# Weight casts in short rows dealt out with the input tiles, and value loads on GpSimd's queue

## The chip, the cores and the metric

The kernel runs on all 8 cores of one Trainium2 chip, each with its own program and data; no core waits for another by a semaphore. A core has five engines with in-order instruction queues: PE (TensorE, matrix products), DVE (VectorE), ACT (ScalarE), POOL (GpSimd) and SP (SyncE, which here only issues transfers). A transfer (DMA) is issued from an engine's queue and carried out by 16 DMA engines that all queues of the core share. Transfers issued by SP stand in the profile as queue q1, those issued by POOL as q0. A transfer that changes the data type (f32 to bf16, a "cast") is issued by POOL.

The metric is device microseconds of the slowest core: 3292.41 us is the median of three runs shown (3288.11 to 3644.07).

## The reference

One layer over a prompt (4 sequences of 8192 tokens, width 1024) and 32 short samples against a cache of 2048 tokens. Cut to what matters here:

```python
xn = rmsnorm(x, norm_mix_g)
proj = xn @ w_in                       # q latent, kv latent, rotary key, rg_x, rg_gate
q = einsum(rmsnorm(c_q, q_norm_g), w_uq);  c_kv = rmsnorm(c_kv_raw, kv_norm_g)
o_mla = attention(q, c_kv, k_rope)     # 8 heads, block-causal, chunk 64
h = linear_scan(a, u, h0)              # RG-LRU: conv, two gates, recurrence over time
o_rg = h * gelu(rg_gate)
x = x + concat([o_mla, o_rg]) @ w_out
up = rmsnorm(x, norm_ffn_g) @ w_ffn_up # 2 * 2816 columns
x = x + (gelu(conv3(up)[:, :2816]) * conv3(up)[:, 2816:]) @ w_ffn_down
y = rmsnorm(x, final_norm_g)
```

All weights and inputs are f32; the kernel multiplies in bf16.

## The kernel before, in words

Two cores share one sequence. Each goes through all 8192 tokens in 64 tiles of 128 tokens, four tiles to a block, 16 blocks, to make keys, values and the recurrence. Every second block is its own (slots k = 0 to 7): for these 512 tokens it also makes queries, attention over everything so far, the output projection ("o"), the up projection in 22 pairs of 128 columns ("u") and the down projection ("d").

The code is a set of generators, one per stage and engine: X (tiles `XT` loaded, normed, transposed), K (keys `kn_s`, `kr2_s` and values `vs_s` written to DRAM), Q, R (recurrence), S, V and O (attention), F, T, G and H (projections and the ConvFFN), D and E (samples and tail), C and W (constants, weights). Each `yield` gives a priority. A planner inside the kernel (`plan`) runs them once against estimated durations and fixes, per engine, one order of instructions; the chip then runs these five orders, held together by semaphores. A change of a generator on one engine can so move instructions on all of them.

What is needed for the rest:

- **Weights.** `W_IN`, `W_UQX`, `W_UKP`, `W_UV`, `W_RGA`, `W_RGI` are cast straight into SBUF. The others are cast once from f32 in DRAM to bf16 in DRAM (`wrgx_s`, `wrgg_s`, `wout_s`, `wup_s`, `wdn_s`) and loaded from there again and again: by R through three buffers `WR`, by F through five buffers `WF`, both issued by SP.
- **Casts** (`C_gp` L521 and L522, `W_gp` L569, L575 and L579). `wrgx_s` and `wrgg_s` are one transfer each, `wout_s` two, `wup_s` 22, `wdn_s` two. A `wup_s` cast waits for the one four before it; nothing else holds them but the planner's order.
- **Attention** goes by chunks of 1024 keys, 288 in all (`ACH`). For each, SP issues `KX` in two transfers (L1524, L1527) and `VS` (L1533), three buffers of each; a `VS` load waits until the AV products of the chunk three before it are done.
- **POOL** also computes: the small row statistics `STS` (L606, L763, L1124, L1724 and the power behind each), copies, and one product `ACB` (L1903) per up pair.

The loads of the input tiles wait for the tile two before them, so that a late tile holds all that is made of it.

## Time and profile before

| | |
|---|---|
| runs shown | 3288.11, 3292.41, 3644.07 us, median 3292.41 |
| profiled execution | 3297.51 us, span of its slowest core (7) 3296.5 us |
| cores | spans 3278.2 to 3296.5 us, granted clock 0.932 to 0.946 |
| PE | 2700.4 us busy, 82% |
| ACT, DVE, POOL | 66%, 60%, 20% |
| q1 (issued by SP) | 361,232 packets, 554.06 MB, 60.4% of the 16 engines |
| q0 (issued by POOL) | 10,720 packets, 28.94 MB, 6.9% of the 16 engines |

The bytes of a queue are counted as written, so that a cast of 1 MB f32 stands with 0.5 MB. "Share" is the time that packets took, summed and divided by 16 engines times the stretch. A transfer's time to landing runs from its issue to its last semaphore increment. In the chain of waits every piece is what the next one waited for; a piece named after a DMA is the time from its issue to its landing, and "another core or an unknown queue" is a landing that the chain could not name.

### The profile page before, as it was taken

Reading aid. Unit: us, or ns where it says so; the run is one execution under the profiler, and the core shown is the slowest. Engines: PE = TensorE matmul, PEld = TensorE weight load, DVE = VectorE, ACT = ScalarE, POOL = GpSimd, SP = SyncE. Lnnn points to the kernel's source line nnn. Section 1 sums busy time; section 2 is a strip of 40 time slices with the busy share of each in tenths; the row PEclk is TensorE's granted clock in tenths of the full one; section 3 lists DMA queues with packets and bytes.
Section 4 is the critical chain, followed back from the end, with each engine's and each line's share of the span. In section 5 each row is a group of like instructions: output and inputs, shape, how many; then the busy total and the mean of one; then the engine's idle time right before and its main releaser. Section 6 shows DMA issues by size and latency. Waiting matters only on the chain.

```text
span 3296.5 us, 54285 instructions; the slowest of 8 cores (3278.2 to 3296.5 us)
## 1 busy us (share of the span) xinstructions
PE 2700.4 (82%) x13804; PEld 1243.1 (38%) x13804; DVE 1975.2 (60%) x3203; ACT 2167.3 (66%) x3204; POOL 675.8 (20%) x1303
## 2 busy tenths in 40 slices
PE   1455278889898989898999999999998899995675
PEld 1222133434433434344444444444443344442332
DVE  1356378975796588547865586456653356513892
ACT  1245266766775778578777888688976778862441
POOL 2122123322231123012211122021210112100331
PEclk9878689999999999999999999999999999997898
DMA  9478855558846775678458955776567776675556
GB/s 152 93 149 148 124 148 150 151 160 229 223 147 183 220 213 150 185 220 219 143 169 219 257 150 165 213 226 182 152 168 174 216 177 158 169 213 176 153 160 211
DMA packets 372249, 586.47 MB, mean 178 GB/s; under 512 B 117280, under 2 KB 141664, under 8 KB 371088
## 3 DMA queue, kind: packets, MB, share of 16 engines
q1 hardware_dynamic: 361232, 554.06, 60.4%
q0 software_dynamic: 10720, 28.94, 6.9%
q8 instruction: 127, 2.08, 0.3%
q14 instruction: 170, 1.39, 0.2%
HBM read 546.69 MB, written 86.59 MB: 192 GB/s over the span
## 4 chain that ended last, share of the span: by engine, by line
PE 55%; DMA 11%; ACT 9%; issue 9%; DVE 8%; another core or an unknown queue 3%; POOL 2%; SPq 2%; DVEq 0%; ACTq 0%; POOLq 0%
PE PSA L1815 13%; PE PSA L1834 8%; PE PSA L1612 6%; PE PSA L1613 5%; PE PSA L1545 5%; PE PSA L1546 5%; ACT PT L1556 3%; PE PSA L1460 3%; DMA WF<-wout_s 2%; PE PSA L1793 2%; DMA XT<-xp 2%; PE PSA L962 1%; DMA WF<-wdn_s 1%; DMA y<-XM 1%
## 5 line engine op out<-in xcount | busy, mean ns | idle before, releaser
L1556 ACT ACTIVATE PT<-PSA 128x1024 bf16<-128x1024 f32 (+2 forms) x1152 | 1103.7, 990 | 336.8 <-PE PSA L1546 300.6
L1815 PE MATMUL PSA<-XN2T,WF 128*128 128x512 bf16 x2816 | 677.4, 387 | 42.4 <-ACT RA L2132 23.4
L1612 PE MATMUL PSA<-PT,VS 128*128 128x512 bf16 (+1 forms) x1152 | 434.1, 378 | 96.1 <-ACT PT L1556 78.2
L1545 PE MATMUL PSA<-QT,KX 128*128 128x512 bf16 (+1 forms) x1152 | 434.0, 378 | 43.9 <-ACT PT L1556 39.1
L1546 PE MATMUL PSA<-QT,KX 128*128 128x512 bf16 (+2 forms) x1152 | 429.0, 373 | 0.0
L1613 PE MATMUL PSA<-PT,VS 128*128 128x512 bf16 (+2 forms) x1152 | 427.0, 372 | 0.0
L1815 PEld LDWEIGHTS PSA<-XN2T,WF 128*128 128x128 bf16 x2816 | 273.8, 99 | 391.0 <-issue 93.3
L1903 POOL TENSOR_TENSOR ACB<-ACB,ACA 128x512 f32<-128x512 f32 x176 | 247.5, 1406 | 675.8 <-DVE ACB L1880 675.7
L1834 PE MATMUL PSA<-WF,HT 128*128 128x512 bf16 x1408 | 342.6, 382 | 39.1 <-DMA WF<-wdn_s 34.5
L1612 PEld LDWEIGHTS PSA<-PT,VS 128*128 128x128 bf16 x1152 | 112.8, 98 | 290.2 <-issue 205.3
L1834 PEld LDWEIGHTS PSA<-WF,HT 128*128 128x128 bf16 x1408 | 135.9, 98 | 206.9 <-issue 58.3
L1545 PEld LDWEIGHTS PSA<-QT,KX 128*128 128x128 bf16 x1152 | 113.1, 98 | 195.2 <-issue 82.9
L1859 ACT ACTIVATE ACB<-PSA,CST 128x512 f32<-128x512 f32 x176 | 136.7, 777 | 60.7 <-PE PSA L1815 57.0
L1859 ACT ACTIVATE ACA<-PSA,CST 128x512 f32<-128x512 f32 x176 | 136.9, 778 | 55.0 <-PE PSA L1815 47.8
L1875 DVE SCALAR_TENSOR_TENSOR ACA<-PSA,CST,ACA 128x511 f32<-128x511 f32 x176 | 130.8, 743 | 54.5 <-ACT ACA L1859 52.4
L1875 DVE SCALAR_TENSOR_TENSOR ACB<-PSA,CST,ACB 128x511 f32<-128x511 f32 x176 | 130.6, 742 | 45.2 <-ACT ACB L1859 41.8
L1370 DVE SCALAR_TENSOR_TENSOR XC<-RX,CST,XC 128x512 f32<-128x512 f32 (+1 forms) x204 | 151.3, 742 | 9.4
L1546 PEld LDWEIGHTS PSA<-QT,KX 128*128 128x128 bf16 x1152 | 113.2, 98 | 114.4 <-issue 4.4
L1460 PE MATMUL PSA<-XNT,WR 128*128 128x512 bf16 x512 | 134.5, 408 | 25.7 <-DMA WR<-wrgx_s 12.9
L1920 DVE SCALAR_TENSOR_TENSOR HT<-GF,ACB 128x512 bf16<-128x512 f32 x176 | 120.3, 683 | 49.2 <-POOL ACB L1903 27.5
L1613 PEld LDWEIGHTS PSA<-PT,VS 128*128 128x128 bf16 x1152 | 113.2, 98 | 86.5 <-issue 3.9
L597 ACT ACTIVATE XNP<-XT 128x1024 bf16<-128x1024 f32 x64 | 67.8, 1059 | 113.0 <-DMA XT<-xp 88.7
(288 smaller groups left out, 4132.9 us busy)
## 6 DMA issues: line engine op xcount, KB each, us to landing
WF<-wup_s SPq DMA_DIRECT2D x352, 256.0 KB, 2.9
WF<-wdn_s SPq DMA_DIRECT2D x352, 256.0 KB, 4.3
VS<-vs_s SPq DMA_DIRECT2D x288, 256.0 KB, 4.4
KX<-kn_s SPq DMA_DIRECT2D x288, 128.0 KB, 3.8
KX<-kr_s SPq DMA_DIRECT2D x288, 128.0 KB, 4.0
XT<-xp SPq DMA_DIRECT2D x64, 512.0 KB, 7.0
WF<-wout_s SPq DMA_DIRECT2D x128, 256.0 KB, 7.5
WR<-wrgx_s SPq DMA_DIRECT2D x68, 256.0 KB, 6.0
```

What stands on the lines that cost most here:

```text
L1370: q.e.scalar_tensor_tensor(out=x, in0=r_x(c, b)[:, :, j:j + L], scalar=w[:, j:j + 1], in1=x, op0=ALU.mult, op1=ALU.add).then_inc(*R_dve.ma ...
L1460: i = q.e.matmul(PS[p][:, 0:N], WR[w % 3][:, k, :], xs[:, k, :], start=k == 0, stop=k == 7)
L1545: q.e.matmul(PSP[p][:, 0:n0], KX[i % 3][:, tt * 128:(tt + 1) * 128], QT[:, h, l0:512], start=True, stop=True)
L1546: q.e.matmul(PSP[p][:, n0:n0 + n1], KX[i % 3][:, (tt + 1) * 128:(tt + 2) * 128], QT[:, h, l1:512], start=True, stop=True).then_inc(*A_qk.m ...
L1556: q.e.activation(out=PT[m % 3][:, 0:n0 + n1], in_=PSP[banks.of("s", k, h, u)][:, 0:n0 + n1], func=AF.Exp, scale=SCALE).then_inc(*A_act.mar ...
L1612: q.e.matmul(PS[a][:, l0:512], VS[i % 3][:, tt, :], PT[m % 3][:, 0:n0], start=u == 0, stop=False)
L1613: q.e.matmul(PS[a][:, l1:512], VS[i % 3][:, tt + 1, :], PT[m % 3][:, n0:n0 + n1], start=False, stop=u == 4 * k + 3).then_inc(*A_av.mark("v ...
L1815: i = q.e.matmul(PS[p], WF[w % 5][:, c * 128:(c + 1) * 128], XN2T[:, c, :], start=c == 0, stop=c == 7)
L1834: i = q.e.matmul(PS[p], HT[:, 2 * c + x, tk], WF[w % 5][:, x * 512:(x + 1) * 512], start=c == 0 and x == 0, stop=c == 10 and x == 1)
L1859: i = q.e.activation(out=(ACB if isb else ACA)[j % 2][:], in_=PS[p], func=AF.Identity, scale=CST[:, C_FCW + ch * 3 + 2:C_FCW + ch * 3 + 3] ...
L1875: q.e.scalar_tensor_tensor(out=ac[:, 1:512], in0=PS[p][:, 0:511], scalar=CST[:, C_FCW + ch * 3 + 1:C_FCW + ch * 3 + 2], in1=ac[:, 1:512], ...
L1903: q.e.tensor_tensor(out=ACB[j % 2][:], in0=ACB[j % 2][:], in1=ACA[j % 2][:], op=ALU.mult).then_inc(*G_pool.mark("ab", k, j))
```

## The change

Three things are changed.

- Casts are cut to pieces. `W_IN` is loaded in 8 pieces, `W_UQX` in 3, `wrgx_s` and `wrgg_s` in 4 each; `wout_s` is cast in 8 pieces, `wup_s` in 44, `wdn_s` in 22, 256 KB of bf16 each.
- Casts are dealt out. The four of `wrgg_s` wait for the square of input tiles 0 to 3 (`X_act "sq"`); the 74 of `wout_s`, `wup_s` and `wdn_s` wait, four at a time, for tiles 2 to 20, and each for the one sixteen before it. `GFIN` waits for tile 8.
- The `VS` loads move from SP's queue to POOL's, in a generator of their own.

```diff
     def C_gp(q):
...
-        q.e.dma_start(out=W_IN[:], in_=w_in_d).then_inc(*L_win.mark())
+        for k in range(8):
+            q.e.dma_start(out=W_IN[:, k, :], in_=w_in_d[:, k, :]).then_inc(*L_win.mark(k))
...
-        q.e.dma_start(out=wrgx_s, in_=w_rgx_d).then_inc(*L_rgx.mark())
-        q.e.dma_start(out=wrgg_s, in_=w_rgg_d).then_inc(*L_rgg.mark())
+        for c in range(2, 4):
+            q.e.dma_start(out=wrgx_s[:, c], in_=w_rgx_d[:, c]).then_inc(*L_rgx.mark(c))
...
+        for c in range(4):
+            q.wait_ge(*X_act.at("sq", c))
+            q.e.dma_start(out=wrgg_s[:, c], in_=w_rgg_d[:, c]).then_inc(*L_rgg.mark(c))
+            yield -1.0
...
+    CASTS = ([("o", n_, c_) for n_ in range(2) for c_ in range(4)] +
+             [("u", j_, s_) for j_ in range(NPAIR) for s_ in range(2)] +
+             [("d", n_, c_) for n_ in range(2) for c_ in range(11)])
+
+    def w_tile(kind, a, c, out, up, down):
+        if kind == "u":
+            return up[a, c].rearrange("p k n -> p (k n)")
+        return (out if kind == "o" else down)[a, :, 2 * c:2 * c + 2, :].rearrange("p a n -> p (a n)")
+
     def W_gp(q):
-        for n in range(2):
-            q.e.dma_start(out=wout_s[n].rearrange("p j n -> p (j n)"),
...
-        for j in range(NPAIR):
-            if j >= 4:
-                q.wait_ge(*L_wup.at(j - 4))
...
+        for i, x in enumerate(CASTS):
+            t = 2 + i // 4
+            q.wait_ge(*X_act.at("sq", t))
+            if i >= 16:
+                q.wait_ge(*L_cast.at(*CASTS[i - 16]))
+            q.e.dma_start(out=w_tile(*x, wout_s, wup_s, wdn_s), in_=w_tile(*x, w_out_d, w_up_d, w_dn_d)
+                          ).then_inc(*L_cast.mark(*x))
+            yield at_p(t // 4, (t % 4) * 0.1)
...
             q.e.dma_start(out=KX[i % 3][64:128, :], in_=kr2_s[:, c * 1024:(c + 1) * 1024]).then_inc(*L_kr.mark(i))
             yield a_prio(k, h, 4 * c - 4)
+
+    def A_gp(q):
+        for i, (k, h, c) in enumerate(ACH):
             if i >= 3:
+                k3, h3, c3 = ACH[i - 3]
                 q.wait_ge(*A_av.at("v", k3, h3, 4 * c3 + 3))
             q.wait_ge(*W_vs.at(8 * c + 6))
             q.wait_ge(*W_vs.at(8 * c + 7))
             q.e.dma_start(out=VS[i % 3][:], in_=vs_s[h, :, c * 8:c * 8 + 8, :]).then_inc(*L_vs.mark(i))
```

How the casts stand at the start of POOL's queue before (the row statistics are `STS`; the shape is what one transfer is cut into, rows by elements of a row):

```order
L606 TENSOR_SCALAR STS<-STS 128x1
L609 TENSOR_TENSOR STS<-STS,CON 128x1
L1955 TENSOR_SCALAR STS<-STS 80x1
L1958 TENSOR_TENSOR STS<-STS,CON 80x1
L569 DMA wout_s<-w_out 32x16384 x2
L575 DMA wup_s<-w_up 16x16384 x3
L763 TENSOR_SCALAR STS<-STS 128x1
L766 TENSOR_TENSOR STS<-STS,CON 128x1
```

The same place of POOL's queue with the change:

```order
L617 TENSOR_SCALAR STS<-STS 128x1
L620 TENSOR_TENSOR STS<-STS,CON 128x1
L543 DMA wrgg_s<-w_rgg 128x1024
L590 DMA wout_s<-w_out 128x1024 x4
L774 TENSOR_SCALAR STS<-STS 128x1
L777 TENSOR_TENSOR STS<-STS,CON 128x1
L590 DMA wout_s<-w_out 128x1024
L784 CAST CKVB<-CKV 128x256
L590 DMA wout_s<-w_out 128x1024 x3
```

Rows of 16,384 elements (64 KB read) became rows of 1024 (4 KB read), 128 of them to a transfer.

A little later on POOL, when the first attention chunks are due (blocks 1 and 2), the change has:

```order
L590 DMA wup_s<-w_up 16x8192 x4
L816 MEMSET PTH 128x4x16
L590 DMA wup_s<-w_up 16x8192
L1548 DMA VS<-vs_s 128x1024 x2
L590 DMA wup_s<-w_up 16x8192
L1548 DMA VS<-vs_s 128x1024
L590 DMA wup_s<-w_up 16x8192
L1348 COPY HST<-RV 128x1 x2
```

The `w_up` pieces stand with 16 rows of 8192 elements, not 128 rows of 1024: a piece `up[a, c]` is one unbroken stretch of DRAM on both sides, and is cut into 16 equal rows (32 KB read, 16 KB written). Before, a `wup_s` cast had 16 rows of 16,384.

In the middle of the program, SP's queue before (KX and VS are attention's loads, kn_s from KP a store of a block's keys, WF the weights of the projections):

```order
L1533 DMA VS0<-vs_s 128x1024
L678 DMA kn_s<-KP1 128x512
L1524 DMA KX1<-kn_s 64x1024
L1527 DMA KX1<-kr2_s 64x1024
L1533 DMA VS1<-vs_s 128x1024
L1668 DMA WF1<-wout_s 128x1024
L1668 DMA WF2<-wout_s 128x1024
```

And POOL's queue with the change, in the same stage (L1730 is the row statistic of the projections, L617 that of an input tile, L1348 a copy of the recurrence):

```order
L1730 TENSOR_SCALAR STS<-STS 128x1
L1733 TENSOR_TENSOR STS<-STS,CON 128x1
L1548 DMA VS1<-vs_s 128x1024
L1348 COPY HST<-RV 128x1 x2
L617 TENSOR_SCALAR STS<-STS 128x1
L620 TENSOR_TENSOR STS<-STS,CON 128x1
L1548 DMA VS2<-vs_s 128x1024
L1548 DMA VS0<-vs_s 128x1024
```

The value loads, with their wait for a free buffer, now stand between POOL's row statistics instead of between SP's loads.

## Rows read from the trace of the kernel before

**Rows 1.** Busy time by stretch: start:end, us, busy us of each engine, PEclk, DMA share, GB/s
```profile
...
core 7: us, PE busy (x) PEld busy (x) DVE busy (x) ACT busy (x) POOL busy (x), PEclk, DMA share, GB/s
...
0.00:415.00 415.00, 163.89 (x813) 78.36 (x813) 163.25 (x267) 132.08 (x228) 89.85 (x219) 0.80 0.78 133
415.00:3000.00 2585.00, 2348.83 (x11972) 1078.84 (x11973) 1620.20 (x2460) 1943.41 (x2695) 520.06 (x933) 0.98 0.67 185
...
```
**Rows 2.** Chain of waits, first 420 us: start, us, what; the seven long landings
```profile
...
19.95 39.71 DMA XT<-xp
...
61.72 38.10 another core or an unknown queue
...
198.31 13.08 DMA vs_s<-VX
...
228.88 11.16 DMA WR<-wrgx_s
...
249.42 14.31 DMA KX<-kr_s
...
304.66 20.25 DMA kn_s<-KP
...
359.32 55.26 another core or an unknown queue
...
```
**Rows 3.** DMA queues from 38 to 92 us: packets, MB, share of 16 engines
```profile
...
q0 software_dynamic: 280, 5.64, 91.6%
q1 hardware_dynamic: 282, 1.02, 9.7%
...
```
**Rows 4.** DMA queues from 360 to 412 us
```profile
...
q0 software_dynamic: 272, 5.65, 90.2%
q1 hardware_dynamic: 261, 0.94, 9.3%
...
```
**Rows 5.** DMA queues from 100 to 180 us, no cast in flight
```profile
...
q1 hardware_dynamic: 8010, 8.35, 44.5%
...
XT<-xp SPq DMA_DIRECT2D x6, 512.0 KB, 4.8
```
**Rows 6.** DMA issues, whole run: tile, queue, count, KB each, median us to landing
```profile
...
VS<-vs_s SPq DMA_DIRECT2D x288, 256.0 KB, 4.4
...
wup_s<-w_up POOLq DMA_DIRECT2D x22, 512.0 KB, 12.6
...
CKVB<-cckv POOLq DMA_DIRECT2D x16, 256.0 KB, 5.1
...
W_UKP<-w_ukp POOLq DMA_DIRECT2D x1, 256.0 KB, 25.0
W_UV<-w_uv POOLq DMA_DIRECT2D x1, 256.0 KB, 26.8
...
```
**Rows 7.** Lines L823 and L575, issues on POOL: ns min/median/max
```profile
...
L823 POOL DMA_DIRECT2D CKVB<-cckv x16: 742/803/884, 2580.0 to 2896.0; - x16
...
L575 POOL DMA_DIRECT2D wup_s<-w_up x22: 486/516/1005, 29.5 to 351.4; - x22
...
```
**Rows 8.** Tile VS: its loads' issues on SP, its AV products on PE
```profile
...
L1612 PE MATMUL PSA<-PT,VS x1152: 269/379/634, 223.5 to 2989.9; 128*128 128x512 bf16 x192
...
L1533 SPq DMA_DIRECT2D VS<-vs_s x288: 319/326/3765, 216.8 to 2961.6; - x144
...
```
**Rows 9.** PE's waits, 415 to 3000 us: us in total, times, longest
```profile
...
PE PSA L1793 <- DMA WF<-wout_s: 18.9, 14, 9.6
PE PSA L1834 <- DMA WF<-wdn_s: 12.2, 5, 8.3
...
```
**Rows 10.** SP's waits for the AV products, whole run
```profile
...
SPq L102 <- PE PSA L1613: 183.9, 161, 11.3
...
```
**Rows 11.** POOL's waits, 415 to 3000 us
```profile
...
POOL ACB L1903 <- DVE ACB L1880: 623.9, 147, 16.2
POOL STS L1724 <- ACT XNF L1706: 216.4, 23, 30.5
POOL STS L1124 <- ACT CQN L1116: 212.5, 20, 30.5
...
POOL STS L1724 <- ACT XNF L1714: 140.8, 26, 30.2
...
```

More of the change, by code:

```diff
@@ L499, in C_sp @@
         yield -9.0
+        q.wait_ge(*X_act.at("sq", 8))
         q.e.dma_start(out=GFIN[:], in_=gfin_d).then_inc(*L_gfin.mark())
-        yield -0.9
+        yield 0.0
     def C_gp(q):
-        q.e.dma_start(out=IDB[:], in_=ident_d).then_inc(*L_id.mark())
-        q.e.dma_start(out=W_IN[:], in_=w_in_d).then_inc(*L_win.mark())
         q.e.memset(CON[:, 0:1], 0.25)
@@ L508, in C_gp @@
         q.e.memset(CON[:, 2:4], 1.0).then_inc(*C_pool.mark("con"))
+        q.e.dma_start(out=IDB[:], in_=ident_d).then_inc(*L_id.mark())
+        for k in range(8):
+            q.e.dma_start(out=W_IN[:, k, :], in_=w_in_d[:, k, :]).then_inc(*L_win.mark(k))
         q.e.memset(HST[:], 0.0)
@@ L513, in C_gp @@
         yield -9.0
-        q.e.dma_start(out=W_UQX[:], in_=w_uqx_d).then_inc(*L_wq.mark())
+        for c in range(2):
+            q.e.dma_start(out=wrgx_s[:, c], in_=w_rgx_d[:, c]).then_inc(*L_rgx.mark(c))
+        for k in range(3):
+            q.e.dma_start(out=W_UQX[:, k, :, :], in_=w_uqx_d[:, k, :, :]).then_inc(*L_wq.mark(k))
         q.e.dma_start(out=UKT, in_=w_ukt_d).then_inc(*L_ukt.mark())
@@ L520, in C_gp @@
         yield -9.0
-        q.e.dma_start(out=wrgx_s, in_=w_rgx_d).then_inc(*L_rgx.mark())
-        q.e.dma_start(out=wrgg_s, in_=w_rgg_d).then_inc(*L_rgg.mark())
+        for c in range(2, 4):
+            q.e.dma_start(out=wrgx_s[:, c], in_=w_rgx_d[:, c]).then_inc(*L_rgx.mark(c))
         yield -8.0
@@ L565, in C_vec @@
         yield -9.0
-    def W_gp(q):
-        for n in range(2):
-            q.e.dma_start(out=wout_s[n].rearrange("p j n -> p (j n)"),
-                          in_=w_out_d[n].rearrange("p j n -> p (j n)")).then_inc(*L_wout.mark(n))
-            yield -0.3
-        for j in range(NPAIR):
-            if j >= 4:
-                q.wait_ge(*L_wup.at(j - 4))
-            q.e.dma_start(out=wup_s[j].rearrange("b p k n -> (b p) (k n)"),
-                          in_=w_up_d[j].rearrange("b p k n -> (b p) (k n)")).then_inc(*L_wup.mark(j))
-            yield -0.3 + 0.03 * j
-        for n in range(2):
-            q.e.dma_start(out=wdn_s[n].rearrange("p j n -> p (j n)"),
-                          in_=w_dn_d[n].rearrange("p j n -> p (j n)")).then_inc(*L_wdn.mark(n))
-            yield 0.5
+    CASTS = ([("o", n_, c_) for n_ in range(2) for c_ in range(4)] +
[5 more added lines that the diff above has]
+        return (out if kind == "o" else down)[a, :, 2 * c:2 * c + 2, :].rearrange("p a n -> p (a n)")
+    def W_gp(q):
+        for i, x in enumerate(CASTS):
[6 more added lines that the diff above has]
+            yield at_p(t // 4, (t % 4) * 0.1)
     def X_sp(q):
@@ L953, in K_mm @@
     def K_mm(q):
-        q.wait_ge(*L_win.at())
+        q.wait_ge(*L_win.at(7))
         for b in range(NBLK):
@@ L1153, in Q_mm @@
     def Q_mm(q):
-        q.wait_ge(*L_wq.at())
+        q.wait_ge(*L_wq.at(2))
         for k in range(NOWN):
@@ L1665, in F_sp @@
                 q.wait_ge(*F_pe.at("wf", i - 5))
-            if kind == "o":
-                q.wait_ge(*L_wout.at(x[3]))
-                q.e.dma_start(out=WF[i % 5][:], in_=wout_s[x[3], :, 2 * x[4]:2 * x[4] + 2, :].rearrange(
-                    "p a n -> p (a n)")).then_inc(*L_wf.mark(i))
-            elif kind == "u":
-                q.wait_ge(*L_wup.at(x[2]))
-                q.e.dma_start(out=WF[i % 5][:], in_=wup_s[x[2], x[3]].rearrange("p k n -> p (k n)")
-                              ).then_inc(*L_wf.mark(i))
-            else:
-                q.wait_ge(*L_wdn.at(x[3]))
-                q.e.dma_start(out=WF[i % 5][:], in_=wdn_s[x[3], :, 2 * x[4]:2 * x[4] + 2, :].rearrange(
-                    "p a n -> p (a n)")).then_inc(*L_wf.mark(i))
+            y = (kind,) + x[-2:]
+            q.wait_ge(*L_cast.at(*y))
+            q.e.dma_start(out=WF[i % 5][:], in_=w_tile(*y, wout_s, wup_s, wdn_s)).then_inc(*L_wf.mark(i))
             yield f_pri(*x) - 0.02
@@ L1997, in D_mm @@
         q.wait_ge(*L_id.at())
-        q.wait_ge(*L_win.at())
+        q.wait_ge(*L_win.at(7))
         q.wait_ge(*D_dve.at("xn"))
@@ L2016, in D_mm @@
         yield DP
-        q.wait_ge(*L_wq.at())
+        q.wait_ge(*L_wq.at(2))
         q.wait_ge(*D_dve.at("cqt"))
@@ L2091, in E_sp @@
                 q.wait_ge(*R_pe.at("w", w - 3))
-            if x[0] == "o":
-                src = wout_s[x[1], :, 2 * x[2]:2 * x[2] + 2, :].rearrange("p a n -> p (a n)")
-            elif x[0] == "u":
-                src = wup_s[x[1], x[2]].rearrange("p k n -> p (k n)")
-            else:
-                src = wdn_s[x[1], :, 2 * x[2]:2 * x[2] + 2, :].rearrange("p a n -> p (a n)")
+            src = w_tile(*x, wout_s, wup_s, wdn_s)
             q.e.dma_start(out=WR[w % 3][:].rearrange("p a n -> p (a n)"), in_=src).then_inc(*L_wr.mark(w))
```

9 lines of the change are left out of this document (4 added, 5 removed).

## The prediction

> **What bounds the kernel now.** I read the busy times by stretch first, then the chain of waits where they are worst, then the two DMA queues there, and last the waits of the engines that the change touches.
>
> By stretch [rows 1], two kernels stand behind one another. From 415 to 3000 us PE is busy 2348.83 of 2585 us, 91%. There PE is the bound; a transfer that comes a little earlier is worth little. In the first 415 us PE is busy 163.89 us, 39%, and no other engine does better. All weight casts lie in that stretch.
>
> The chain [rows 2] shows what that stretch waits for: seven landings of 11 to 55 us, 191.9 us together, of tiles and stores of 64 to 512 KB. An input tile with no cast in flight lands in 4.8 us [rows 5], a value load over the whole run in 4.4 us [rows 6]. With 5 us each as the normal price the seven cost 191.9 - 35 = 157 us too much.
>
> The queues show why. From 38 to 92 us [rows 3] q0, which carries the casts, had 91.6% of the DMA engines and 280 packets; q1, which carries everything else, had 282 packets and 9.7%. From 360 to 412 us [rows 4] it is 272 against 261, and 90.2% against 9.3%. The engines serve the two queues one packet for one packet, and a cast's packet is long. For the 5.64 MB in rows of 32 KB written that is 172 rows; 91.6% of 16 engines over 54 us is 791 us, so 4.6 us a row. q1 meanwhile moved 1.02 MB, 19 GB/s; later 0.94 MB in 52 us, 18 GB/s. With no cast in flight it moved 8.35 MB in 80 us, 104 GB/s [rows 5]. So while long cast rows are in flight, work that hangs on q1 runs at 18% of its pace and loses 82%. The casts are 21.5 MB written (22 x 0.52 for `wup_s`, 2 x 2.88 for `wdn_s`, 4 x 1.05 for the rest); at the 104 GB/s of [rows 3] that is 207 us, and 82% of it 170 us: near the 157 that the chain gives. I take 157.
>
> **The change part by part.**
>
> *Casts in rows of 4 KB read (`wrgx_s`, `wrgg_s`, `wout_s`, `wdn_s`; 38 pieces of 256 KB).* A row is now 2 KB written. At the pace of [rows 3], 5.64 MB over 791 us or 7.1 GB/s per engine, it takes 0.29 us. A 4 KB packet of q1 takes, from 8.35 MB at 44.5% of 16 engines in 80 us [rows 5] (14.7 GB/s per engine), 0.28 us. One for one, q1 gets 4 KB per 0.57 us and engine, 115 GB/s, above the 104 that it asked for when alone. So these casts stop costing anything; for what is uneven I leave 8 us (bounds 0 and 20). That the cast itself goes faster in short rows is not shown; its pace is kept.
>
> *`wup_s`, the larger half, is not cut to 4 KB.* The order shows 16 rows of 8192 elements: 32 KB read, 16 KB written, half of before. There are 704 such rows, 44 per engine, 2.3 us each. Per cast row q1 moved 5.9 KB in [rows 3] (1.02 MB over 172 rows) and 3.7 KB in [rows 4] (0.94 MB over 251 rows of 22.5 KB). With 0.3 to 0.4 us for that a turn is 2.65 us, and q1 gets 23 to 35 GB/s, 22 to 33% of 104. 44 turns are 117 us, of which work on q1 loses 67 to 78%: 78 to 91 us if it hangs on q1 throughout. It does not. Before, the same reckoning for `wup_s` gives 22 turns of 5 us, 82% of it lost, 90 us; the chain shows 13.08 + 11.16 + 14.31 + 20.25 less 20 for the four landings beside 18 of these casts, 39 us, and 4/22 of 90, 16 us, for the four casts in the first stall: 55 us, 0.61 of it. But then at most four were in flight; now sixteen are, so that q0 seldom runs dry. With 0.61 of 78 to 91 the cost is 48 to 55 us, with all of it up to 91; I take 60, near the lower end, since that is the share the rows show.
>
> Together: 157 - 8 - 60 = 89 us come back.
>
> *`W_IN` in 8 pieces, `W_UQX` in 3, `GFIN` later.* The same bytes on the same queue; the first tile needs all of `W_IN` as before, and `GFIN` is not needed before the first down projection. Nothing, within 5 us either way.
>
> *Waits on tiles and on the cast sixteen before, in POOL's queue.* Behind them stand the row statistics of the tiles and blocks, on which DVE and then PE wait. A cast ahead lands every 2.3 to 2.65 us while q0 is full, and that stretch is priced as lost already; nothing is added.
>
> *VS loads, off SP.* SP loses 288 issues of 0.326 us [rows 8], 94 us, and waits of 183.9 us for the AV products [rows 10]. Who gains is who waits for what stood behind them: PE waited 18.9 us and 12.2 us for projection weights after 415 us [rows 9], 31 us. I give a quarter of it back, 8 us (bounds 0 and 31).
>
> The Trainium skill says in "DMA: Bandwidth & Descriptors", section "Issuing engines are not separate DMA queues", that all issuing engines share the 16 DMA engines and that spreading issues saves only the sequencer's issue time; by it the first 31 us would shrink to a part of the 94 us that nobody waits for, and the 8 us to nothing.
>
> *VS loads, onto POOL.* The nearest issues on POOL took 0.516 us (`wup_s`) and 0.803 us (`CKVB`, 512 short rows) [rows 7]; 288 of them are 149 to 231 us on an engine that is busy 520 of 2585 us [rows 1]. They land in about 5.1 us as `CKVB` does, against 4.4 [rows 6]. What hides that: the 288 chunks run from 223.5 to 2989.9 us [rows 8], 9.6 us each, and with three buffers a load has two chunks, 19.2 us, less 5.1 of landing: 14 us of room. Nothing, then, in the long stretch; without that room each load would cost what it comes late.
>
> In the first slots the VS loads stand in q0 behind up to 16 `wup_s` pieces, 16 x 2.3 = 37 us. The stretch is already priced as half lost; I add 5 us (bounds 0 and 37).
>
> **The sum.** 3297.5 (the profiled execution) - 89 - 8 + 5 = 3205.5 us. The median of the runs shown is 5.1 us below that execution, so 3200 us.
>
> **The rivals.**
>
> *The long `wup_s` rows eat most of it.* Sixteen in flight keep q0 full, work on q1 loses the upper 91 us, the 4 KB casts cost their 20, the VS loads wait the whole 37 once, and SP gives nothing back: 157 - 91 - 20 - 37 = 9 us, or 3283; I give this case 3265, between that and the forecast's own upper end. For it: the one-for-one turns of [rows 3, 4], and that small pieces were not used where most bytes are. Against: before, work on other engines covered 39% of that loss.
>
> *Many small transfers pay for themselves.* The number of cast transfers from DRAM to DRAM goes from 28 to 82. In "DMA: Bandwidth & Descriptors", section "Rules for kernel authors", the Trainium skill asks for at least 1 MiB per DMA, and its section "Anatomy of one DMA" puts a fixed cost of about 2.0 us on each. The rows do not show such a cost in series: `W_UKP` and `W_UV`, 256 KB each and issued one after the other, land 25.0 and 26.8 us after their issue [rows 6], no further apart than their bytes need at 114 GB/s (2.3 us). If each of the 54 new transfers held q0 for that 2.3 us again, 124 us more of a full q0 at the 0.61 of above would take back 76 of the 89 us: 3276.
>
> *The first 415 us run free.* All 157 us come back, with the 31 us of PE's waits: 3297.5 - 188 - 5, or 3104; half way there, 3150. For it: DMA engines are busy 78% in that stretch [rows 1], so there is room. Against: the 32 KB rows.
>
> *Slower: POOL's queue holds attention.* POOL is in order, and a VS load now stands behind whatever POOL waits for. After 415 us that is 623.9 us for the up pairs (147 times, longest 16.2) and 216.4, 212.5 and 140.8 us for row statistics, 69 times, 8.3 us each, longest 30 [rows 11]. Where such a wait outlasts the 14 us of room, the AV products stop, and with them ACT and the statistics that POOL waits for. If each of the 69 longer waits holds a load 4 us beyond its room, that is 276 us, less the 92: 3476; at 2.5 us each, 172 us, less 92: 3372. The point where it decides is 1.3 us each for no gain, 2.3 us for slower by 2%. For it: the mutual order in the middle of the program, where loads and statistics alternate. Against: mean waits are well under the room, and SP had the same in-order waits before, with PE held 31 us by them in 2585.
>
> **How the numbers follow.** A measurement of this kernel tells about 2%, 66 us, from no change: faster means under 3226.6 us, slower above 3358. Forecast as worked out, 0.53, its own range 3160 to 3240 (`wup_s` at 35 to 91 us), nine tenths of it faster; long rows eat most, 0.18, no change; fixed cost, 0.05, no change; free run, 0.14, faster; POOL's queue, 0.08, slower; 0.02 for the rest. Faster 0.48 + 0.14 + 0.01 = 0.63; no change 0.05 + 0.18 + 0.05 = 0.28; slower 0.09. The range leaves out the slower case and the better half of the free run: 3130 to 3272.
>
> **What the changed profile would show.** If right: in the first 100 us the input tiles land in under 10 us, and the two landings of 38 to 40 us and the one of 55 us are gone from the chain; while `wup_s` is cast, q0 still has over three quarters of the DMA engines and landings of 10 to 20 us remain there; PE's busy share from slot 1 on is as before; VS lands in about 5 us once the casts are over, and PE's waits for it stay at a few us. It is wrong if tiles still land in 20 us beside 4 KB rows (then packets are not served one for one), if `wup_s` is cast without long landings (then the free run holds), or if PE or ACT waits for VS in the middle of the run.

## The result, and the profile after

The changed kernel takes 3273.09 us, the median of 15 runs (3260.64 to 3611.71), against 3292.41 us before. The ratio is 0.9948 with a 95% interval of 0.993 to 0.9966: some 17 us faster, which a limit of 2% calls the same. Forecast were 3200 us and a range of 3130 to 3272. Some executions of every kernel here are slowed on one die; the comparisons leave them out, so that a few numbers below rest on one or two runs, which is said there.

Busy time by stretch, slowest core (6) of the profiled execution of 3273.09 us; columns as in [rows 1]:

```profile
core 6: us, PE busy (x) PEld busy (x) DVE busy (x) ACT busy (x) POOL busy (x), PEclk, DMA share, GB/s
0.00:415.00 415.00, 204.20 (x1013) 98.05 (x1014) 216.49 (x353) 166.92 (x288) 149.54 (x335) 0.77 0.80 142
415.00:3000.00 2585.00, 2340.26 (x11820) 1070.79 (x11818) 1581.34 (x2382) 1902.91 (x2638) 658.15 (x1172) 0.98 0.65 185
```

In the first 415 us PE does 40 us more than before (204.20 against 163.89); then it does 8.6 us less (2340.26 against 2348.83), and POOL's busy time there grows from 520.06 to 658.15.

The chain of waits in the first 415 us, its seven longest pieces (start, us, what), to be held against [rows 2]:

```profile
7.38 17.86 DMA wrgx_s<-w_rgx
26.52 15.46 DMA XT<-xp
45.21 13.56 DMA XT<-xp
75.39 18.41 DMA kn_s<-KP
153.19 20.72 DMA kn_s<-KP
232.51 17.68 DMA XT<-xp
301.04 12.70 DMA XT<-xp
```

The pieces of 38 to 55 us are gone, but seven of 12 to 21 us stand there, 116.4 us together where [rows 2] has 191.9. The first is a cast itself; the next two are input tiles beside casts in short rows.

The queues while the first of these tiles lands, from 27 to 42 us (packets, MB, share of 16 engines):

```profile
q0 software_dynamic: 743, 1.39, 61.6%
q1 hardware_dynamic: 493, 1.56, 39.0%
```

The same from 20 to 100 us:

```profile
q0 software_dynamic: 3509, 7.46, 78.1%
q1 hardware_dynamic: 1917, 5.16, 24.3%
```

Against [rows 3] q1 is better off: 1.56 MB in 15 us is 104 GB/s, the rate of [rows 5], where it had 19; over the 80 us it is 65. But the two shares add up to 100%, and the tile of 512 KB, which lands in 4.8 us without casts [rows 5], took 15.46, with two more loads of 512 KB in flight on q1 beside it.

The value loads over the whole run, their landing (KB each, median us) against [rows 6]:

```profile
VS<-vs_s POOLq DMA_DIRECT2D x288, 256.0 KB, 3.9
```

Their issue on POOL (ns, min/median/max; first and last start), against [rows 8]:

```profile
L1548 POOL DMA_DIRECT2D VS<-vs_s x288: 536/577/1026, 191.3 to 2958.9; - x144
```

POOL's waits from 415 to 3000 us (us in total, times, longest), against [rows 11]:

```profile
POOL VS L1548 <- PE PSA L1628: 828.4, 197, 22.3
POOL ACB L1909 <- DVE ACB L1886: 364.1, 129, 6.3
POOL STS L617 <- ACT XNP L608: 92.5, 29, 11.7
POOL STS L1730 <- ACT XNF L1712: 90.9, 21, 29.5
POOL STS L1135 <- ACT CQN L1127: 67.6, 18, 8.8
```

The value loads land sooner than before (3.9 us for 4.4). POOL now stands 828.4 us in front of them, and where it waited 623.9, 216.4 and 212.5 us for its own work [rows 11] it waits 364.1, 90.9 and 67.6. It seems to come to that work later, when its inputs are already there.

To see where time is won and lost I use a measure that holds for all kernels here: the start of the n-th of PE's 13,804 matmuls, read from the trace, median of the cores whose records are complete (six in each). "No bytes" (the casts alone without their bytes), "order", "queue" and "thirty more" are experiments below. The two cores left out are not the same in every run, so that differences under some 10 us between two columns are not safe.

| matmul | before | after | casts alone | order | queue | no bytes | thirty more |
|---|---|---|---|---|---|---|---|
| 600 | 287 | 272 | 266 | 274 | 267 | 202 | 282 |
| 1200 | 508 | 464 | 463 | 470 | 463 | 356 | 506 |
| 2400 | 793 | 739 | 751 | 748 | 749 | 643 | 811 |
| 3000 | 920 | 885 | 876 | 894 | 878 | 777 | 939 |
| 4200 | 1188 | 1157 | 1144 | 1163 | 1152 | 1047 | 1206 |
| 7200 | 1842 | 1804 | 1793 | 1810 | 1814 | 1701 | 1856 |
| 10200 | 2465 | 2432 | 2415 | 2438 | 2445 | 2333 | 2481 |
| 11400 | 2717 | 2700 | 2671 | 2702 | 2705 | 2592 | 2735 |
| 13800 | 3275 | 3254 | 3228 | 3253 | 3265 | 3153 | 3297 |

The change is 54 us ahead at matmul 2400 and 21 at the end. Two questions follow: why only 54, where 89 were to come back, and who takes the rest.

### The profile page after: what moved, and what is told of

Its sections match the earlier page's. It is cut to its first block, busy times and chain, and to the rows that moved or that the text cites. A ratio compares the mean times of both kernels' runs of the same rounds, so it can differ in the third digit from the quotient of the medians.

```text
span 3272.0 us, 54442 instructions; the slowest of 8 cores (3240.1 to 3272.0 us)
## 1 busy us (share of the span) xinstructions
PE 2717.9 (83%) x13804; PEld 1249.4 (38%) x13804; DVE 1983.1 (61%) x3203; ACT 2158.9 (66%) x3204; POOL 871.8 (27%) x1654
## 4 chain that ended last, share of the span: by engine, by line
PE 56%; DMA 13%; issue 9%; DVE 8%; ACT 8%; POOL 3%; SPq 3%; DVEq 0%; ACTq 0%; POOLq 0%
PE PSA L1821 13%; PE PSA L1840 8%; PE PSA L1627 6%; PE PSA L1628 6%; PE PSA L1560 5%; PE PSA L1561 5%; DMA WF<-wout_s 4%; DMA WF<-wdn_s 3%; ACT PT L1571 3%; PE PSA L1799 3%; PE PSA L1471 2%; DMA XT<-xp 2%; DMA kn_s<-KP 1%; PE PSA L1496 1%; DMA y<-XM 1%
## 5 line engine op out<-in xcount | busy, mean ns | idle before, releaser
L1548 POOL DMA_DIRECT2D VS<-vs_s x288 | 168.5, 585 | 937.4 <-PE PSA L1628 845.8
```

The costliest lines, as they stand in the source:

```text
L1548: q.e.dma_start(out=VS[i % 3][:], in_=vs_s[h, :, c * 8:c * 8 + 8, :]).then_inc(*L_vs.mark(i))
```

## The experiments

**The two halves of the change.** The theories: A, the landings were the cost, and the change still pays for long rows; B, the early stretch is held by its own chain of steps and the casts lay beside it; C, the casts gain as summed and the value loads take it back. First the casts alone, with the value loads back in SP's steps; the value loads alone are the reverse of this edit in the kernel before.

```diff
             yield a_prio(k, h, 4 * c - 4)
-
-    def A_gp(q):
-        for i, (k, h, c) in enumerate(ACH):
             if i >= 3:
-                k3, h3, c3 = ACH[i - 3]
                 q.wait_ge(*A_av.at("v", k3, h3, 4 * c3 + 3))
...
-        pool=dict(C=C_gp, W=W_gp, A=A_gp, X=X_gp, K=K_gp, Q=Q_gp, R=R_gp, F=F_gp, G=G_gp, D=D_gp, E=E_gp),
+        pool=dict(C=C_gp, W=W_gp, X=X_gp, K=K_gp, Q=Q_gp, R=R_gp, F=F_gp, G=G_gp, D=D_gp, E=E_gp),
```

> The changed kernel with the value loads back on SP's queue, so that only the casts are changed. Theory A: within 10 us of the changed kernel, 3265 to 3285 (the 8 us for SP's relief lost, the 5 us behind the casts won). Theory B: within 15 us of the changed kernel. Theory C: 3200 to 3230, the sum of the prediction without the move.

Measured: 3247.42 us (3238.83 to 3253.26, 4 runs), ratio 0.983 (0.9804 to 0.9856).

> The kernel before with only the value loads moved to GpSimd's queue. By the prediction's sum: 3292 - 8 = 3284, 3260 to 3295. Theory A and B: within 10 us of the kernel before. Theory C: slower by 30 to 90 us, 3320 to 3380.

Measured: 3339.33 and 3349.58 us, two runs, where the kernel before had 3301.29 to 3305.30 beside it: some 42 us slower, without an interval. So the casts alone give 1.7%, 56 us of 3292, and the move takes 1.2%, 39 us, of that back (0.983 to 0.9948). By plain times it takes 26 us (3247 to 3273): the kernel before ran some 13 us slower beside the casts alone than beside the changed kernel, which the ratios allow for. C is right on the move. On the casts it isn't: they gain 56 where 89 were summed.

**The casts without their bytes.** The kernel before and the changed one with the same instructions in the same order, but 16 rows of 128 elements to a cast, save a few pieces that all later loads read. So nearly all of the weights are left out.

```diff
-            q.e.dma_start(out=w_tile(*x, wout_s, wup_s, wdn_s), in_=w_tile(*x, w_out_d, w_up_d, w_dn_d)
+            sl = (lambda t: t[0:16, 0:128]) if L_cast.live and i else (lambda t: t)
+            q.e.dma_start(out=sl(w_tile(*x, wout_s, wup_s, wdn_s)), in_=sl(w_tile(*x, w_out_d, w_up_d, w_dn_d))
...
-            q.e.dma_start(out=WF[i % 5][:], in_=w_tile(*y, wout_s, wup_s, wdn_s)).then_inc(*L_wf.mark(i))
+            q.e.dma_start(out=WF[i % 5][:], in_=w_tile("o", 0, 0, wout_s, wup_s, wdn_s)).then_inc(*L_wf.mark(i))
```

> The kernel before in its own order, but each DRAM-to-DRAM weight cast moves only 16 rows of 128 elements, save one piece of the gate weights and one of the output projection, which every later load of that kind then reads: nearly all of the weights' cast is left out, so the values that come out are not the reference's. What is left of the 157 us of long landings is then the price of the casts as a whole. Theory A (the landings were the cost, as predicted, and the changed kernel still pays most of it in the long rows of wup_s): 3297 - 157 = 3140, range 3110 to 3170. Theory B (the first 700 us are held by their own chain of small steps and by the order of work, and the landings lay mostly beside it): the change's own gain and little more, 3240 to 3270. Theory C (the casts cost what was predicted, and the move of the value loads takes it back): as A, near 3140 to 3210, since the value loads are where they were.

> The changed kernel in its own order, with the same cut: nearly all of the weights' cast is left out (16 rows of 128 elements each, two whole pieces kept), so the values are not the reference's. Theory A: the long wup_s rows and what is left of the landings go, 3140, range 3110 to 3170, level with the kernel before so cut. Theory B: the casts have little left to give, 3230 to 3270. Theory C: the price of the value loads' new place shows bare: 30 to 90 us above the kernel before so cut.

Measured: both slower than the kernel before, 1.0233 (1.0171 to 1.0296) and 1.0465 (1.0419 to 1.0511). These two runs answer another question. All later loads read one and the same piece of `wout_s`, and the loads of WF, which for `wup_s` take 2.9 us, took 5.9 (first kernel, landing over the run):

```profile
WF<-wout_s SPq DMA_DIRECT2D x832, 256.0 KB, 5.9
```

So they say nothing on the end. Again, then, with a load of each kind from a piece of its own kind, for the order before and for the casts alone (shown for the latter):

```diff
-            sl = (lambda t: t[0:16, 0:128]) if L_cast.live and i else (lambda t: t)
+            sl = (lambda t: t[0:16, 0:128]) if L_cast.live and i not in (0, 8, 9, 52) else (lambda t: t)
...
-            q.e.dma_start(out=WF[i % 5][:], in_=w_tile("o", 0, 0, wout_s, wup_s, wdn_s)).then_inc(*L_wf.mark(i))
+            q.e.dma_start(out=WF[i % 5][:], in_=w_tile(y[0], 0, 0, wout_s, wup_s, wdn_s)).then_inc(*L_wf.mark(i))
```

> As the first kernel without the casts' bytes, but every later load reads a piece of its own kind (of wup_s for the up projection, of wdn_s for the down projection, of wout_s for the output projection; one piece of each is still cast whole), since in the first one the loads of WF took 5.9 us where wup_s takes 2.9. Nearly all of the weights' cast is left out; the values are not the reference's. In the first one attention of slot 2 ended 108 us earlier than in the kernel before (median of the cores, 955 for 1063), and that lead was lost later, to the longer loads. Theory A (cast landings are a real cost that lasts): 3175 to 3200, the lead of 108 us kept to the end. Theory B (PE's later work takes a lead back, whatever the loads): 3240 to 3270.

Measured: 3217.23 us, one run, beside 3293.11 to 3330.77 of the kernel before. That is between the two theories.

> The changed casts with the value loads on SP's queue (3247 us), with nearly all of the casts' bytes left out and each load from a piece of its own kind; the values are not the reference's. What it gains is what the casts of the change still cost. Theory A (the long wup_s rows and the sixteen in flight still cost about 60 us): 3185, range 3170 to 3200, level with the kernel before so cut. Theory B: under 15 us gained, 3230 to 3250.

Measured: 0.967 (0.9632 to 0.9709), from two runs of 3189 us. With the same order on every engine, the bytes of the change's casts still cost 0.983 - 0.967, 53 us at the end and 108 at matmul 2400 (751 against 643). B falls.

For the kernel before, the run in the same order is the one of 3217.23 us: 88 us under the 3305 that is the median of the kernel before beside it. On cores 0, 1 and 3, complete in both traces, its lead is 128 us at matmul 2400 (median 665 for 793) and 96 at the last one.

The 150 us of the table at matmul 2400, and the 3.3%, 109 us, of the ratio, are more than that, since they compare two orders. Between the two kernels without bytes the one in the order of the casts alone is 28 us faster (3189 for 3217, the latter a single run; 20 at matmul 2400 and 17 at the end on the same three cores). So of the 56 us that the casts alone gain, some 17 to 28 come from the new order and the smaller edits, with no bytes of casts in play; which of them it is, no run here tells. And the kernel with 82 transfers is not slower there than the one with 28: what costs is bytes, not the number of transfers.

The first 415 us of the casts alone (core 4): the queues, then landings of the input tiles and of the keys' store (count, KB each, median us).

```profile
q0 software_dynamic: 7824, 22.12, 44.9%
q1 hardware_dynamic: 35952, 39.22, 39.4%
...
XT<-xp SPq DMA_DIRECT2D x20, 512.0 KB, 9.0
...
kn_s<-KP SPq DMA_DIRECT2D x16, 128.0 KB, 9.7
```

The same stretch without the casts' bytes (core 0):

```profile
q1 hardware_dynamic: 43104, 53.32, 55.8%
q0 software_dynamic: 5344, 4.88, 9.5%
...
XT<-xp SPq DMA_DIRECT2D x24, 512.0 KB, 5.9
...
kn_s<-KP SPq DMA_DIRECT2D x20, 128.0 KB, 2.9
```

Without the casts q1 moves 53.32 MB in 415 us, 128 GB/s; with them 94. It asks for more than the 104 of [rows 5] when it gets it.

**Is it the length of the rows?** Theory A says that what is left is the long rows of `wup_s`. Rows padded so that its pieces are cast in 128 rows of 1024 elements; theory D says that the engines' time is the limit, so that dealing the casts out later would help:

```diff
-    wup_s = dscr("wup_s", [NPAIR, 2, 128, 8, 128])
+    wup_s = dscr("wup_s", [NPAIR, 2, 128, 1088])
```

> The changed casts with the value loads on SP (3247 us), and wup_s in rows padded to 1088 elements, so that its pieces are cast in 128 rows of 1024 elements like the others; the loads of wup_s then read 128 short rows too. Theory A (the long rows of wup_s are what is left of the price): about 50 us gained, 3185 to 3210. Theory D (the engines' time is the limit, with 85% of it taken in the first 415 us, whatever the length of a row): within 15 us, 3232 to 3262.

Measured: 3239.68 and 3268.68 us, two runs, no interval. The order of instructions is that of the casts alone on every engine. In the n-th matmul it is 12 us ahead of them at 4200, 10 at 7200 and level at the end; on the four cores that are complete in both traces, 5 and 2 ahead and 3 behind. Theory A wanted 50.

```diff
-            t = 2 + i // 4
+            t = 8 + i // 4 if i < 8 else 12 + (i - 8) // 6 if i < 52 else 20 + (i - 52) // 4
```

> The changed casts with the value loads on SP (3247 us), dealt out later: the pieces of wout_s with tiles 8 and 9, those of wup_s with tiles 12 to 19, six to a tile, those of wdn_s with tiles 20 to 25, in place of four to a tile from tile 2 on. Rows as they were, 32 KB read for wup_s. Theory A (length of the rows): the long rows hold the same work a little later, within 15 us, 3232 to 3262. Theory D (too many bytes for the 16 engines in the first 415 us): 25 to 60 us gained, 3190 to 3222.

Measured: 0.9864 (0.9779 to 0.9948), from two runs. At matmul 600 it is 45 us ahead of the casts alone (221 for 266), at 1200 still 9, at 2400 8 behind: the lead is gone once the casts have come. Theory D's gain isn't there; but the planner made another order of the new waits, so that the run does not test the casts' place alone.

> Both edits: short rows of wup_s, dealt out later. Theory A: as the short rows alone, 3185 to 3210. Theory D: as the later casts alone, within 10 us. If both are at work the gains add: 3165 to 3185, near the kernel without the casts' bytes, of which the fast runs were at 0.967 of the kernel before.

Measured: 0.9882 (0.9811 to 0.9953). Nothing adds up here, since neither edit gains.

The direct question is what one more cast in short rows costs:

```diff
+            if L_cast.live and x[0] != "u":
+                q.e.dma_start(out=dum_s[i if i < 8 else i - 44], in_=w_tile(*x, w_out_d, w_up_d, w_dn_d)
+                              ).then_inc(L_dum.sems[0], 16)
```

> The kernel with the casts alone (0.983, 3247 us), but each of the 30 pieces of wout_s and wdn_s is cast twice, the second time into a store that nobody reads: 30 more casts of 256 KB in short rows beside the 82. Theory A, and the prediction's step for short rows (they cost nothing): within 5 us, 0.982 to 0.985. Theory K (a cast costs by its bytes, whatever its rows: 56 us for 82 pieces by the kernel without their bytes, 0.967): 56 x 30 / 82 = 20 us more, 0.987 to 0.991.

Measured: 1.0047 (1.0013 to 1.0082), 2.2% or 71 us above the casts alone; 2.4 us for each of the 30. In the table it is 43 us behind them at matmul 1200, 60 at 2400 and 69 at the end. Landings over the run:

```profile
wdn_s<-w_dn POOLq DMA_DIRECT2D x22, 256.0 KB, 19.9
dum_s<-w_dn POOLq DMA_DIRECT2D x22, 256.0 KB, 21.7
```

A piece of 256 KB at the casts' pace of [rows 3] (5.64 MB in 54 us at 91.6%, 114 GB/s) is 2.3 us of all 16 engines. The traces of short rows bear that out. q0 over the first 600 us (packets, MB, share of 16 engines) in the kernel before, the casts alone, the one with `wup_s` in short rows too, and the one with thirty more:

```profile
q0 software_dynamic: 2272, 24.74, 31.9%
...
q0 software_dynamic: 9264, 24.75, 34.6%
...
q0 software_dynamic: 14192, 24.75, 31.3%
...
q0 software_dynamic: 13584, 32.61, 44.6%
```

That is 191, 208, 188 and 268 us of all 16 engines. Short rows take no less engine time than long ones for the same bytes, and thirty more pieces take 60 us more, 2.0 us each. They cost that and some more. Short rows are not free.

Theory K fails too, with 20 us expected. The 77 casts whose bytes were left out above cost 0.7 us each at the end, 1.4 at matmul 2400, so that the price is not one rate for every byte. That the engines have less and less time to spare would explain it and is not shown; the extra casts also make those behind them late (`wdn_s` lands in 19.9 us, 7.9 in the casts alone).

**The move: order or queue?** Moving a load changes two things: who issues it, and the order that the planner makes of everything. They can be taken apart, since the orders are fixed lists: plan with the load on one engine, then put its steps into the other engine's list at their planned times.

```diff
     order, span = plan(programs, banks)
+    names, at = order["pool"], TIMES["pool"]
+    due = [t for n, t in zip(names, at) if n == "A"]
+    order["pool"] = [n for n in names if n != "A"]
+    new, old = [], list(zip(TIMES["sp"], order["sp"]))
+    for t, n in old:
+        while due and due[0] < t:
+            new.append("B")
+            del due[0]
+        new.append(n)
+    order["sp"] = new + ["B"] * len(due)
+    threads["sp"]["B"] = A_gp
```

> The changed kernel with every engine's order as planned for the value loads on GpSimd, but the loads issued by SP, each at the place in SP's order that its planned time gives. Theory C1 (POOL's queue costs it: issues on POOL, loads behind POOL's waits or POOL's work behind the loads'): as the kernel with the casts alone, 3240 to 3255. Theory C2 (the order of work that the planner makes of the move costs it): as the changed kernel, 3265 to 3285.

Measured ("order" in the table): 0.9934 (0.9889 to 0.9979), as the changed kernel. The new order costs 1.0%, 34 us, with no load on POOL at all. PE's waits for WF in slots 2 to 7 of this kernel (748 to 2960 us):

```profile
PE PSA L1844 <- DMA WF<-wdn_s: 30.9, 15, 12.1
...
PE PSA L1803 <- DMA WF<-wout_s: 20.4, 20, 3.6
```

The same of the casts alone (752 to 2930 us):

```profile
PE PSA L1836 <- DMA WF<-wdn_s: 10.4, 4, 9.0
PE PSA L1795 <- DMA WF<-wout_s: 5.5, 8, 2.0
```

That is 51.3 us against 15.9, 35 us more, about what the order costs there (in the table it is 3 us ahead at 2400, 31 behind at 11400 and 25 at the end). The two are read on cores 2 and 4; on cores 1, 2, 3, 5 and 7, each against itself, it is 20 to 38 us more. The sums fit; that these waits are the price of the order is not shown by a run of its own.

> The changed casts in the order planned for value loads on SP, but the loads issued by POOL at the place in its order that their planned time gives. Theory C1: as the changed kernel, 3265 to 3285. Theory C2: as the kernel with the casts alone, 3235 to 3255; by the 8 us that the prediction gave for SP's relief a little under it.

Measured: 0.9939 (0.9916 to 0.9963). But this kernel had a fault: planned in one step with the value load, the key load came into SP's list only where the value load could start. The run with exactly the order of the casts alone, only the 288 loads moved to POOL's list:

```diff
+    steps = [i for i, n in enumerate(names) if n == "A"][1::2]
+    due = [at[i] for i in steps]
+    order["sp"] = [n for i, n in enumerate(names) if i not in set(steps)]
+    threads["pool"]["B"] = A_gp
```

> The changed casts with the value loads issued by POOL, and every other instruction in exactly the order of the kernel with the casts alone (0.983). The earlier kernel of this kind (0.9939) was not that: there key loads and value loads were planned as one step, so that the key loads came into SP's order only where the value loads could start, and PE waited 6.8 us for them in slots 2 to 7, against 1.3. Theory C1 (POOL's queue costs by itself): 0.990 to 0.996 again. Theory C3 (only the order costs; in the earlier kernel it was the late key loads): 0.980 to 0.986.

Measured ("queue" in the table): 0.9914 (0.9883 to 0.9945). POOL's queue costs 0.8%, 28 us, by itself. It is level with the casts alone up to matmul 3000 and then falls behind evenly: 8 us at 4200, 21 at 7200, 30 at 10200, 37 at the end. The loads are not late: they land in 4.3 us against 4.4. What is late is POOL's own work. DVE's longest waits for POOL in slots 2 to 7 of this kernel (750 to 2935 us):

```profile
DVE HT L1938 <- POOL ACB L1921: 59.0, 37, 3.4
DVE XM L1789 <- POOL STS L1745: 21.8, 16, 3.1
DVE XNP L631 <- POOL STS L624: 17.5, 16, 1.8
```

The same of the casts alone (752 to 2930 us):

```profile
DVE HT L1922 <- POOL ACB L1905: 24.8, 20, 1.5
DVE XM L1773 <- POOL STS L1729: 17.6, 16, 2.4
...
DVE XNP L627 <- POOL STS L620: 12.2, 13, 1.6
```

POOL stands 902 us there in front of the value loads' buffers, in 225 waits. The product for the up pairs, which comes behind a value load in POOL's queue, holds DVE for 59.0 us instead of 24.8; all rows of DVE's waits for POOL add up to 151.4 us in this stretch, where the casts alone have 94.3. Between the same two matmuls (2400 and 13,000, mean of the four cores complete in both) it is 157 against 99; PE waits 14 us more for DVE there, 23 us more in all, and the stretch is 30 us longer. Is it POOL's waiting, or the time of 288 issues on POOL? The issues alone, small and waiting for nothing:

```diff
+    def A_dm(q):
+        for i in range(len(ACH)):
+            q.e.dma_start(out=dum_s[i], in_=ident_d[:, 0:32]).then_inc(L_dum.sems[0], 16)
+            yield
```

> The kernel with the casts alone (0.983, value loads on SP) and, in POOL's order at the places where the value loads stood in the kernel of the same order (0.9914), 288 small transfers of 128 rows of 128 bytes into a store that nobody reads, which wait for nothing. They hold POOL for their issue only, estimated at the 0.58 us of a value load's issue there, 168 us in all. Theory L (the issues themselves cost, by the time that they hold POOL): 0.989 to 0.994. Theory M (POOL's 902 us of standing in front of full buffers costs, with its own work behind it): 0.981 to 0.985. In between: both.

Measured: 3250.57 us (3245.68 to 3253.17, 5 runs), 3 us above the casts alone. The ratio is 0.9872 (0.9843 to 0.99), 14 us above them, since the kernel before ran 11 us faster beside this one than beside that. In the n-th matmul it ends 5 us ahead of the casts alone by the six cores, 7 behind by four of them. Its issues on POOL (ns, min/median/max):

```profile
L1555 POOL DMA_DIRECT2D dum_s<-ident x288: 522/547/1078, 189.2 to 2914.0; - x144
```

So 288 x 0.547 us, 158 us of POOL's time, cost between nothing and 14 us: by its times that is Theory M, by its ratio the "both" in between. DVE's waits for POOL stay those of the casts alone (97.3 us in all, and 24.8 for the up product again). What is left of the 28 us, half or more, is the waits' by exclusion. One run speaks against them as the whole story: the faulty kernel of above with each load 5 us later in POOL's list.

```diff
-    due = [t for n, t in zip(names, at) if n == "A"]
+    due = [t + 5.0 for n, t in zip(names, at) if n == "A"]
```

> The changed casts in the order planned for value loads on SP, the loads issued by POOL, but each set into POOL's order 5 us later than its planned time; the loads have some 16 us from issue to first use and land in 4.9. Without the 5 us this kernel stood at 0.9939 of the kernel before (3276 against 3297), the one with the loads on SP at 0.983. Theory G (POOL stands in front of a full buffer, 794 us in slots 2 to 7, and its row statistics behind it come late): the wait is gone when POOL comes to it, 0.982 to 0.987. Theory H (the price is the 288 issues of 0.58 us themselves, or value loads and key loads landing beside each other from two queues): no change, 0.991 to 0.997.

Measured: 0.9928 (0.9893 to 0.9963). POOL's wait for VS in slots 2 to 7 (745 to 2940 us) fell from 793.7 to

```profile
POOL VS L1561 <- PE PSA L1641: 367.3, 91, 11.9
```

and nothing came back. Its key loads are late as well, so it can't decide; whether half the waits should have brought back half the price stays open.

**Storage in pieces.** A try at the loads that PE waits for, `wout_s` and `wdn_s` stored so that each load reads 256 KB in one stretch, with the casts alone, with the changed kernel, and together with the padded `wup_s`:

```diff
-    wdn_s = dscr("wdn_s", [2, 128, NPAIR, 512])
-    wout_s = dscr("wout_s", [2, 128, 8, 512])
+    wdn_s = dscr("wdn_s", [2, 11, 128, 1024])
+    wout_s = dscr("wout_s", [2, 4, 128, 1024])
```

> The changed casts with the value loads on SP (0.983), and wout_s and wdn_s stored piece by piece, so that a load of WF reads 256 KB in one stretch, as for wup_s, in place of 128 rows of 2 KB that lie 8 or 22 KB apart. If the stretch is what makes a load of wup_s land in 2.9 us, where those of wdn_s take 4.3 and of wout_s 7.1, all land in about 3, and PE's waits for WF (15.9 us in slots 2 to 7) go: 0.977 to 0.980. If not, 0.982 to 0.985.

> The changed kernel with the same storage. Theory I (the price of the order planned for value loads on POOL is PE's wait for WF, 49.5 us in slots 2 to 7 where the order for SP has 15.9): 0.981 to 0.987, within 15 us of the kernel with the casts alone so stored. If the order costs in another way: it gains no more than that kernel does from the storage, 0.988 to 0.993.

> The casts in short rows throughout (wup_s padded), wout_s and wdn_s stored piece by piece, value loads on SP: the version that should beat both. With 11 us from the short rows of wup_s (the gain in the median of the cores of the two undisturbed profiles) on top of the kernel with this storage alone: 0.972 to 0.978; if neither does anything 0.983.

Measured, in this order: 0.9831 (0.9796 to 0.9866), 0.9919 (0.9889 to 0.9949), and 0.9821 (0.9768 to 0.9874, from two runs). Landings over the run in the first of them:

```profile
WF<-wup_s SPq DMA_DIRECT2D x352, 256.0 KB, 2.8
WF<-wdn_s SPq DMA_DIRECT2D x352, 256.0 KB, 4.5
WF<-wout_s SPq DMA_DIRECT2D x128, 256.0 KB, 7.4
```

No load lands sooner for lying in one stretch, so the second run is no test of the order's price. The version to keep is the casts alone: it beats both kernels (0.983 against 0.9948 and 1), and nothing here shows a better one.

## Why the prediction was wrong, step by step

The forecast was 73 us too fast. Two terms make that up, to 2 us: 33 us in the casts (89 summed, 56 measured) and 42 in the move (3 of gain summed, 39 of loss measured by the ratios; 26 by plain times).

*What bounds the kernel* held in kind: PE's stretch from 415 us on gives nothing back [rows 1], and the casts are a price of the first stretch. The size did not hold. The chain gave 157 us [rows 2]; without the bytes, in the same order, it is 128 at matmul 2400 and some 88 at the end, from one run. The sum took a lead in the first stretch for a lead at the end.

*"So these casts stop costing anything"*, 8 us, is the step that failed. Thirty more such casts cost 2.4 us each, not nothing. Its rate for q1, 115 GB/s, is near the 104 that are read while the first tile lands, but partly by luck: over 80 us it is 65; the pace of q1's 4 KB packets comes from [rows 5], whose packets are 1 KB in the mean (8010 for 8.35 MB); and beside short rows the packets went 743 to 493, not one for one. The conclusion fails even where the rate holds. A rate that once sufficed [rows 5] was taken for all that the queue could use; freed of casts it takes 128 GB/s over 415 us. And the casts were to cost nothing because q1 gets its turns, while q0's packets take as much engine time as before (208 us of all 16 engines against 191): in the first 100 us both queues together fill the 16 engines, and a tile shares them with whatever else is in flight.

*`wup_s` as the larger half*, 60 us, put the price in the wrong place. Short rows there bring at most some 12 us in mid-run and none that the end shows. The two terms together, 68 us, came near the 53 that are left at the end by luck: at matmul 2400 it is 108. So the casts' bytes became cheaper by 20 us at matmul 2400 (128 to 108; on cores 1 and 3 alone 130 to 92) and by about 35 at the end (88 to 53), where 89 were summed; the other 17 to 28 us of the gain are a term that the sum does not have.

*`W_IN` and others, nothing*, was not tried apart. *POOL's waits on casts, nothing*, agrees: in the first 415 us no wait of POOL for a cast stands among its longest.

*VS off SP, 8 us of gain*: none. In exactly the same order it is 28 us slower. *VS onto POOL, nothing*, was right for the load (it lands in 3.9 us, and after 415 us no wait of PE or ACT for VS is left) and looked the wrong way. Priced was the room that a load has; put at nothing was the work of POOL that stands behind a load whose buffer is still in use, 828 us of waits. That work is late (in the kernel of the same order DVE waits 157 us for POOL against 99), and the waits' part of the 28 us is half or more, by exclusion. The slower rival names that queue, but with the load late behind the statistics. What happened is its mirror image, at 28 us instead of 172 to 276.

*The order.* The prediction used the planned order to read shapes and casts, and gave the move itself no price for it. The new order costs 34 us without any load on POOL. Order and queue do not add up: 34 and 28 us alone, 39 together.

The rivals: "long rows eat most" (3265) has the nearest time, and its mechanism is refuted by the short rows, twice: in the run of `wup_s` alone and in the one with all storage in pieces (0.9821 against 0.9831). "Many small transfers" is refuted by the kernels without bytes: the one with 82 is not slower than the one with 28. The free run needed all 157.

Of the checks, the long landings of 38 to 55 us are gone, as said, and VS lands in about 5 us or less. Input tiles under 10 us in the first 100 did not come: 15.46 and 13.56 us, the sign "tiles still land in 20 us beside 4 KB rows" in kind. Its stated reading (packets not served one for one) fits the counts; engines that are full would do it too, and no run separates the two.

## What to carry to other kernels

A transfer that nobody waits for is not free because its rows are short: price it by the engine time of its bytes, and ask whether the engines have that time to spare where it runs. When a load is moved to another engine's queue, ask first what that engine does behind the load's wait, not only whether the load is in time. To find out what a piece of work costs, run the same order with and without it; two orders compared give the price of both changes. And where a planner sets the order, take a move apart: the same order with another issuer, and the other order with the same issuer, cost two runs and price each. Here both cost something, and the two do not add up.

## What the runs showed of the hardware

In [rows 3, 4] the packets of the casts and of q1 come near one for one: 280 against 282 and 272 against 261. These counts include packets of a few bytes; of the full ones there are 172 against some 250 and 251 against 230. With cast rows of 2 KB written it is 743 against 493 while a tile landed and 3509 against 1917 over 80 us. The Trainium skill, in "DMA: Bandwidth & Descriptors", section "Queues, rings and completion order", has each engine go round the queues a packet at a time. The long rows come near that; the short ones don't show it, though the trace doesn't say that q1 had a packet ready at every turn.

Issuing from POOL is slower than from SP (0.577 us by the median of the changed kernel's value loads, against 0.326 [rows 8]), and 288 such issues cost between nothing and 14 us. The same page, section "Issuing engines are not separate DMA queues", says that spreading issues over engines saves only the time of issuing. The runs agree and go further: here even that saved nothing, and the move cost 28 us in the same order.

Loads of 256 KB landed in 2.9 us (`wup_s`), 4.2 (`wdn_s`) and 6.9 (`wout_s`) in the changed kernel, and storing the slower ones in one stretch did not change that (4.5 and 7.4). So it is not how their rows lie; what it is, is not shown. Why 832 loads from one piece of `wout_s` took 5.9 us, also where those of `wup_s` take 2.9, is left open as well.
